# Router beside the LayerNorm of the last three tiles, token choice in two joined halves, last LayerNorm on VectorE alone

## The edit

1. The last group's LayerNorm leaves `output_projection`. `OutputRows`, its buffers and semaphores now live in a scope of their own that lasts until routing ends. `output_projection` goes up to the first two groups' pieces (`before_last`), and the generators of the last 20 pieces are handed to `routing` in `sides`, which calls them among the router's own instructions on SyncE, ScalarE and VectorE.
2. The router's tiles 0 to 5 come from H2 in DRAM into two of the buffers of the experts' weights (`raw`); tiles 6 to 8 are read from the LayerNorm's own buffer. The weights' first loads wait for the transposes of tile 5.
3. All quarters are copied out of PSUM by ScalarE, but for two of tile 8. The logits of all tiles stay in one bank; the softmax is done once for all nine tiles behind the last logits.
4. The choice among the 1024 runs over two halves of 512 in lanes 0 to 15 and 32 to 47 at once, 128 of each half in falling order. The second half's list is reversed, both are turned, and place by place the larger of the two is kept; these are the 128 largest of all.
5. The second LayerNorm is two `scalar_tensor_tensor` on VectorE for all entries, one per unit within the last expert; the sums of entries 2 to 5 move; entry 1 is stored before the loads of the last four units.

```diff
-def output_projection(nc, d):
+OUTPUT_GROUPS = [(0, 1, 2), (3, 4, 5), (6, 7, 8)]
+def output_projection(nc, d, rows, sides):
...
-            side.finish()
+            side.upto(rows.before_last)
...
-        h = s.sb("h", [P, 2, D])
+        h = [raw[:, i].rearrange("p k n -> p (k n)") for i in range(2)]
...
+            def reload(t):
                 sp.wait_ge(pe_t.sem, pe_t.at("t3", t - 2))
                 load(t)
+            sp.dma_start(ident[:], d["ident"]).then_inc(const_in, 16)
+            load(0)
+            sp.dma_start(rw[:].rearrange("p k e -> p (k e)"), d["router_w"]).then_inc(const_in, 16)
+            load(1)
+            sides["sync"].upto(done_before + 5)
...
+            for t in range(2, IN_DRAM - 1):
+                reload(t)
+            sides["sync"].upto(done_before + 7)
+            reload(IN_DRAM - 1)
...
+            sides["sync"].finish()
             sp.dma_start(rows[0][:, 1], d["H2"][0:P, :]).then_inc(rows[1], 16)
+            sp.wait_ge(pe_t.sem, pe_t.at("t3", IN_DRAM - 1))
             for n in range(NRAW):
                 load_unit(sp, d, raw, raw_in, n)
...
+                if t < IN_DRAM:
+                    pe.wait_ge(h_in[t % 2], 16 * (t // 2 + 1))
+                    src = h[t % 2]
+                else:
+                    pe.wait_ge(out_rows.dve_done, out_rows.at("h2", t))
+                    src = out_rows.x[:, t % out_rows.NX]
...
             copy(0)
+            sides["scalar"].upto(done_before + 4)
+            copy(1)
+            copy(2)
+            sides["scalar"].upto(done_before + 4 + out_rows.PER)
+            for t in range(3, IN_DRAM):
+                copy(t)
+            sides["scalar"].finish()
+            for t in range(IN_DRAM, NT):
+                copy(t)
+            act.wait_ge(shifted, 1)
+            act.activation(lg[:], lg[:], ACT.Exp).then_inc(powered, 1)
...
+            sides["vector"].finish()
...
+            link(dve.tensor_reduce(nmax[:], logit, AX.X, ALU.max, negate=True))
+            dve.tensor_tensor(lg[:], logit, each(nmax), ALU.add).then_inc(shifted, 1)
+            dve.wait_ge(powered, 1)
+            link(dve.tensor_reduce(ssum[:], lg[:], AX.X, ALU.add))
+            link(dve.reciprocal(ssum[:], ssum[:]))
...
+            dve.tensor_copy(aff_s[lower], ap_lo[lower])
+            link(dve.tensor_copy(aff_s[upper], ap_hi[upper]))
...
+            for rounds, cur, v, i in ((CAP_S // 8, aff_s, vals, idx), (CAP_C // 8, aff_c, vals_c, idx_c)):
                 for r in range(rounds):
+                    c8 = slice(8 * r, 8 * r + 8)
+                    link(dve.max(v[:, c8], cur[:]))
+                    link(dve.max_index(i[:, c8], v[:, c8], cur[:]))
+                    link(dve.match_replace(cur[:], v[:, c8], cur[:], -1.0))
...
+                    for n, src in enumerate((idx, vals)):
+                        link(dve.tensor_copy(pair[:, n], src[:]))
+                        link(dve.tensor_copy(pair[upper, n], src[upper][:, back]))
...
+            link(dve.tensor_copy(best[:], part(0, upper)))
+            link(dve.tensor_copy(gate_s[:], part(1, upper)))
+            link(dve.tensor_tensor(won[:], part(1, lower), gate_s[:], ALU.is_ge))
+            link(dve.tensor_tensor(gate_s[:], part(1, lower), gate_s[:], ALU.max))
+            link(dve.tensor_tensor(spare_e[:], part(0, lower), best[:], ALU.subtract))
+            link(dve.tensor_tensor(won[:], won[:], spare_e[:], ALU.mult))
+            link(dve.tensor_tensor(best[:], best[:], won[:], ALU.add))
...
-    NORMS = {12: 0, 14: 1, 20: 2, 22: 3, 23: 4}
-    ON_POOL, ON_DVE = (0, 1, 2, 4), (3, 5, 6, 7, CHOSEN, PROMPT)
+    NORMS = {12: (0, 0), 13: (0, 1), 14: (1, 0), 15: (1, 1), 19: (2, 0), 20: (2, 1), 21: (3, 0), 22: (3, 1), 23: (4, 0)}
...
-            for i in range(2):
-                last.affine(pool, i)
...
```

More of the change, by code:

```diff
@@ L2662, in _, with routing @@
                 side.upto(due[n])
-            side.finish()
-def routing(nc, d, keep, raw, raw_in, ident, rows):
+            side.upto(rows.before_last)
+def routing(nc, d, keep, raw, raw_in, ident, rows, out_rows, sides):
     idx_s, gate_s, row_c, gate_c, sel, idx_y = keep
+    HALF_S, TOP = TS // 2, 48
+    lower, upper = slice(0, E), slice(32, TOP)
+    IN_DRAM = out_rows.groups[-1][0]
+    done_before = out_rows.before_last
     with ExitStack() as stack:
@@ L2771, in copy @@
             def copy(t):
-                for q in (0, 2):
+                for q in range(4):
+                    if by_dve(t, q):
+                        continue
                     act.wait_ge(pe_t.sem, pe_t.at(f"t{q}", t))
@@ L2775, in copy @@
                         act.wait_ge(pe_l.sem, pe_l.at("logit", t - 2))
-                    act_c.done(act.activation(hT[:, t % 2, 4 * q:4 * q + 4, :].rearrange("p k t -> p (k t)"), tb[q][:], ACT.Copy), f"c{q}")
+                    act.activation(hT[:, t % 2, 4 * q:4 * q + 4, :].rearrange("p k t -> p (k t)"), tb[q][:], ACT.Copy).then_inc(act_c, 1)
             copy(0)
-            for t in range(NT):
-                if t + 1 < NT:
-                    copy(t + 1)
-                act.wait_ge(dve_g.sem, dve_g.at("max", t))
-                act_e.done(act.activation(lg[:], lp[:, 0:E], ACT.Exp, bias=nmax[:, 0:1], accum_out=ssum[:, 0:1]), "exp")
+            sides["scalar"].upto(done_before + 4)
@@ L2820, in _ @@
-            for rounds, lo, n, at_col in ((CAP_S // 8, TC, TS, 0), (CAP_C // 8, 0, TC, P)):
-                cur = affT[:, lo:lo + n]
-                for r in range(rounds):
-                    c8 = slice(at_col + 8 * r, at_col + 8 * r + 8)
-                    link(dve.max(vals[:, c8], cur))
-                    link(dve.max_index(idx[:, c8], vals[:, c8], cur))
-                    link(dve.match_replace(cur, vals[:, c8], cur, -1.0))
-            link(dve.tensor_copy(idxf[:], idx[:]))
-            dve.tensor_scalar(idxf[:, 0:P], idxf[:, 0:P], float(TC), None, ALU.add).then_inc(chosen, 1)
@@ L2834, in _ @@
                               ident[0:E, 0:E].unsqueeze(2).broadcast_to([E, E, E]), ALU.mult).then_inc(chosen, 1)
             dve.wait_ge(turned, 1)
[L2836 to L2838 removed]
+            part = lambda n, rows: tb[0][:, n * TOP + rows.start:n * TOP + rows.stop]
+            link(dve.tensor_copy(best[:], part(0, upper)))
+            link(dve.tensor_copy(gate_s[:], part(1, upper)))
@@ L3246, in _ @@
                         last.stats(act, *last.STATS[u])
-            for i in (5, 6, 7, last.CHOSEN):
+            last.stats(act, 5, 1)
+            for i in (6, 7, last.CHOSEN):
                 for v in range(2):
@@ L3326, in _ @@
                     if e == E - 1 and u in last.NORMS:
-                        last.norm(dve, last.NORMS[u])
+                        last.norm(dve, *last.NORMS[u])
             rows_y(E - 1, 1)
-            last.norm(dve, 5)
+            last.norm(dve, 4, 1)
+            for v in range(2):
+                last.norm(dve, 5, v)
             dve.wait_ge(last.x_in[last.CHOSEN], 16)
@@ L3333, in _ @@
             for i in range(6, 10):
-                last.norm(dve, i)
+                for v in range(2):
+                    last.norm(dve, i, v)
 def moe(nc, d):
     with ExitStack() as stack:
+        lasting = ExitStack()
+        out_rows, sides = OutputRows(nc, d, Scope(nc, lasting, "or", "right"), OUTPUT_GROUPS), {}
+        output_projection(nc, d, out_rows, sides)
         s = Scope(nc, stack, "moe")
@@ L3346, in moe @@
         rows = s.sb("rows", [P, 2, D]), s.sem("rows_in")
-        routing(nc, d, keep, raw, raw_in, ident, rows)
+        routing(nc, d, keep, raw, raw_in, ident, rows, out_rows, sides)
+        lasting.close()
         experts(nc, d, keep, raw, raw_in, ident, rows)
```

232 lines of the change are left out of this document (105 added, 127 removed).

## The program it belongs to

```python
x = layer_norm(ALPHA * x + gt1 * o, ln1_g[l], ln1_b[l])
h = x * (1 + sc2) + sh2
m = ec_moe(h, router_w[l], exp_w_gate[l], exp_w_up[l], exp_w_down[l])
x = layer_norm(ALPHA * x + gt2 * m, ln2_g[l], ln2_b[l])

def ec_moe(h, router_w, w_gate, w_up, w_down):
    cap = CAP_FACTOR * t // N_EXPERTS
    aff = jax.nn.softmax((h @ router_w).astype(F32), axis=-1)
    gates, idx = lax.top_k(jnp.swapaxes(aff, 1, 2), cap)
    xs = jax.vmap(lambda hb, ib: hb[ib])(h, idx)
    ...
```

## The kernel as it stood

| | us |
|---|---|
| median of 3 runs (4578.45 to 4580.89) | 4578.97 |
| profiled execution, its own time | 4585.06 |
| its span | 4583.3 |
| TensorE busy in the span | 4100.5 |
| VectorE busy | 2569.4 |
| ScalarE busy | 1888.6 |
| GpSimd busy | 484.7 |

### Its profile

How to read it: one execution, slowest core, us unless ns; L and a number is a source line. 1 busy time by engine, 2 the same in 40 slices (tenths; PEclk the granted TensorE clock), 3 DMA queues, 4 the chain that set the end, 5 groups by cost and what they waited for, 6 DMA issues and landing times. The chain is left out here.

```text
span 4583.3 us, 90341 instructions
## 1 busy us (share of the span) xinstructions
PE 4100.5 (89%) x39644; PEld 3423.8 (75%) x39644; DVE 2569.4 (56%) x3058; ACT 1888.6 (41%) x2358; POOL 484.7 (11%) x393
## 2 busy tenths in 40 slices
PE   7999999999957888899769995679999999999994
PEld 4899999999955566788558884657777777777773
DVE  3211244444454455566663765477666666677668
ACT  2111234333324455333333442145555555555556
POOL 1110011111110111101010000001100010001104
PEclk8999999999978999899879997589999999999997
DMA  9553333333346675433247663358988888888986
GB/s 320 191 191 104 88 112 105 117 113 104 102 132 197 221 238 175 129 96 102 90 146 257 245 216 147 141 177 295 300 296 291 292 290 301 293 295 299 301 306 254
DMA packets 598915, 924.32 MB, mean 202 GB/s; under 512 B 155680, under 2 KB 365180, under 8 KB 573420
## 3 DMA queue, kind: packets, MB, share of 16 engines
q1 hardware_dynamic: 560744, 847.42, 54.7%
q0 software_dynamic: 9360, 38.80, 3.3%
q10 hardware_dynamic: 28420, 32.33, 2.3%
HBM read 781.82 MB, written 136.60 MB: 200 GB/s over the span
## 5 line engine op out<-in xcount | busy, mean ns | idle before, releaser
L3261 DVE TENSOR_TENSOR ex_lo<-moe_raw,ex_hi 128x2048 fp32r<-128x2048 f32 x384 | 898.1, 2340 | 420.1 <-ACT ex_hi L3198 420.0
L3198 ACT ACTIVATE ex_hi<-moe_raw 128x2048 fp32r<-128x2048 f32 x384 | 735.7, 1916 | 600.8 <-PE ex_bank L3139 369.9
L881 PE MATMUL proj_acc<-proj_hH,feat_wH 128*128 128x384 f32 x2016 | 685.2, 340 | 10.7 <-DMA rf_up<-in_rw_up 7.4
L881 PE MATMUL proj_acc<-proj_hH,feat_wL 128*128 128x384 f32 x2016 | 676.0, 335 | 0.0
L881 PE MATMUL proj_acc<-proj_hL,feat_wH 128*128 128x384 f32 x2016 | 675.7, 335 | 0.0
L847 DVE TENSOR_TENSOR feat_wL<-proj_raw,feat_wH 128x1024 fp32r<-128x1024 f32 (+1 forms) x84 | 122.2, 1455 | 515.5 <-ACT feat_wH L812 515.4
L881 PEld LDWEIGHTS proj_acc<-proj_hH,feat_wH 128*128 128x128 f32 x2016 | 379.8, 188 | 16.7 <-DMA rf_up<-in_rw_up 7.8
L881 PEld LDWEIGHTS proj_acc<-proj_hL,feat_wH 128*128 128x128 f32 x2016 | 379.9, 188 | 0.0
L881 PEld LDWEIGHTS proj_acc<-proj_hH,feat_wL 128*128 128x128 f32 x2016 | 379.7, 188 | 0.0
L3139 PE MATMUL ex_bank<-ex_hi,ex_xH 128*128 128x512 f32 x1024 | 330.6, 404 | 25.0 <-DVE ex_lo L3261 23.3
L812 ACT ACTIVATE feat_wH<-proj_raw 128x1024 fp32r<-128x1024 f32 (+1 forms) x84 | 87.7, 1043 | 570.7 <-PE proj_acc L881 562.1
(11 more groups left out here) (532 smaller groups left out, 7027.7 us busy)
## 6 DMA issues: line engine op xcount, KB each, us to landing
moe_raw<-in_w_gate SPq DMA_DIRECT2D x256, 512.0 KB, 8.4
moe_raw<-in_w_up SPq DMA_DIRECT2D x256, 512.0 KB, 10.3
moe_raw<-in_w_down SPq DMA_DIRECT2D x256, 512.0 KB, 8.3
md_slab<-in_w_mod SPq DMA_DIRECT2D x64, 1024.0 KB, 5.4
op_wr<-in_w_out SPq DMA_DIRECT2D x96, 512.0 KB, 6.0
proj_raw<-in_w_in SPq DMA_DIRECT2D x82, 512.0 KB, 3.9
hid_ring<-in_w_mod SPq DMA_DIRECT2D x32, 1024.0 KB, 6.7
scratch_FEAT<-feat_out ACTq DMA_DIRECT2D x43, 576.0 KB
```

Source lines behind the costliest of these rows:

```text
L881: last = pe.matmul(acc[n % 2][:, g, 0:SEG], a[:, part, t, :], b[:, k, cols], start=k == 0 and j == 0, stop=k == KT - 1 and j == 2)
L3198: act.activation(hi[:, n % NS], raw[:, n % NRAW], ACT.Copy).then_inc(hi_made, 1)
L3261: dve.tensor_tensor(lo[:, n % NS], raw[:, n % NRAW], hi[:, n % NS], ALU.subtract).then_inc(lo_made, 1)
```

## Measured

Change in run time: -1.5%.

The changed kernel takes **4516.31 us** (median of 4 runs, 4503.45 to 4520.78), the kernel before in the same comparison 4578.71 (median of 4, 4574.75 to 4580.89): a ratio of 0.985, 95% interval 0.9837 to 0.9862. The forecast was 4512, range 4488 to 4534. The profiled execution took 4515.41 us, its span is 4513.6.

| from ... to | before, us | after, us | forecast |
|---|---|---|---|
| span's start ... last eviction | 2806.5 | 2808.3 | - |
| last eviction ... last logits | 129.5 | 93.3 | 91.5 |
| last logits ... first `MAX8` | 1.8 | 4.9 | 5.2 |
| first `MAX8` ... experts' first product | 68.6 | 46.2 | 46.2 |
| experts' first product ... last `ex_lo` | 1521.5 | 1515.1 | 1519.5 |

What follows compares the result with a forecast made beforehand. Bounds: a chain of LayerNorm, TensorE's router and VectorE's choice, then VectorE at the end. Savings 38 - 3.4 + 25.5 - 3.1 = 57.0 us, plus 10, together 67, gave a median of 4512 us, range 4488 to 4534.

Steps and rivals of the forecast that it cites:

- Start of the router: After the last eviction: first transposes at 2813.5, 43.8 us earlier, with the last group's LayerNorm running beside them.
- The router on TensorE: Router's nine tiles: last logits at 2898, the middle of two bounds, 38 us earlier than 2936; TensorE's clock mixed.
- lower bound: Router's earliest end: tiles as before, 78.7 us less 2.3 of softmax waits and 2.5 of its transposes; 2889 with a wait.
- upper bound: Router's latest end: all nine tiles at the lower clock, 10.35 us each, 93.2 us; 2908 with a wait.
- rival 2: Router: TensorE stays at 2.4 GHz and waits for tile 8's `h2`; ends about 2869, 29 us earlier; 4483 us, chance 0.08.
- Softmax, choice, joining: Between logits and experts: softmax behind the loop costs 3.4 us, choice in halves saves 25.5, joining the lists costs 3.1.
- rival 5: Token choice: 48 lanes cost three passes of 16, a round 6.84 us; slower, 4585 us; chance 0.02.
- Weights of the first experts: Their 16 loads, now behind the last stores, land by 2918, some 30 us ahead of need; cost nothing.
- The last LayerNorm: Second LayerNorm, in and behind the last expert: 10 us saved, between 4 and 14; prompt's chain gives back about 1.6.
- Sum: Whole kernel: 57.0 us saved ahead of the experts and 10 at the end, together 67.
- Rivals 3 and 4: Second LayerNorm gives nothing, 4522 us, chance 0.10; router does not run beside the LayerNorm, 4544 us, chance 0.05.
- rival 1: Router: TensorE stays at 1.2 GHz throughout, end at 2908, ten us given back; 4522 us, chance 0.20.

Runs made afterwards that it cites:

- run 5: Changed kernel with the router's logits multiplications moving 64 columns instead of 16: 4477.3 us; with 128 columns: 4480.37 us.
- Run 2: Changed kernel with only the token choice put back to one list, 16 lanes of 1024 without joining: 4536.1 us.
- run 3: Changed kernel with only the second LayerNorm put back as before, on VectorE and GpSimd: 4519.56 us, measured again 4523.71 us.
- Run 8: Changed kernel with ScalarE's sums for entries 3 to 5 of the last LayerNorm put back to their earlier places: 4510.26 us.
- run 7: Changed kernel with the prompt tile's load issued by SyncE between two stores instead of by ScalarE: 4511.1 us.
- run 1: The changed kernel measured again, unchanged: 4508.41 us, ratio 0.984 to the kernel before.
- run 6: 64-column logits in two kernels: the changed one with the LayerNorm finished ahead of the router, 4521.75 us; the kernel before, 4558.47 us.

## Review

### Why the prediction was right, and where it was not

- *Start of the router.* Right: first transposes at 2814.99 with an eviction 1.8 us later than in the profile before. VectorE waited 5.25 us for the sums of tile 6 (6 forecast), `h2` of tile 8 was done at 2872.44 (2864 to 2878), and TensorE did not wait for it.
- *The router on TensorE.* 93.3 us behind the eviction, 91.5 forecast between bounds of 82.5 and 101.5. The middle was near, its reason only in part: the clock rose at the first transposes as in the earlier trace rows and then never again, while the forecast left it mixed. Two of its terms were mis-sized and nearly cancel in the middle. Of the 2.3 us of waits taken off the lower bound, 1.13 lie behind the last logits (at 2937.11 in the kernel before), and the softmax's transposes there hold up what follows by 0.1 to 0.2 each, some 1.4 and not 2.5, so that bound was some 2.2 too low; the upper bound kept 10.35 us a tile, where without those transposes a tile measured 10.13. The step that fails is the reason against rival 2, that waits for copies would make TensorE idler and hold the clock down. TensorE was busy 49.61 of 50 us at 0.50, and run 5 held 2.4 GHz with the same waits to pass. The price of rival 2, 29 us off the forecast, was too small: its end lay 62.5 us behind the eviction, run 5's lies 58.0 behind it. The Trainium skill (TensorE: Matmul & The Clock Gate, Loop structure matters more than you think) says that whether products keep the full clock is decided by the loop nest, and gives products back to back as the good case; that stretch disagrees, and the measurement decides. The sentence of the Trainium skill on transposes (TensorE: Matmul & The Clock Gate, Part 4: PE-mode transpose), which the prediction set against the earlier trace rows, is about TensorE's transpose mode; the trace does not show whether these transposes run in it. In the changed kernel they too brought the clock: between 2814.99 and 2820 TensorE did nothing else.
- *Softmax, choice, joining.* Right to 0.3 us each: 3.1 more (3.4 forecast), 25.4 saved (25.5), 3.0 more (3.1). Lanes are free: a round of 2.29 us on 48 lanes, where rival 5 needed over 6.47. Run 2 confirms the pair together, 23.5.
- *Weights of the first experts.* The 16 loads were issued by 2893.85, and the experts' first product waited only for the end of the block, not for them: cost nothing, as forecast.
- *The last LayerNorm.* 9.8 us by run 3 against 10 forecast, but not where I put it: that the sum came out is luck, because two terms too favourable met one that was left out. Within the expert I left 2 us; measured 0, because ScalarE's earlier sums put a wait for entry 3's load ahead of a `hi`, a queue whose move I had not priced. Run 8 brings 2.8 back. Behind the expert the prompt's chain gave back 3.2 us and not 1.6. The term left out, from VectorE's last instruction to the span's end, brought 3.4: in the kernel before the span ended behind the store of the chosen rows and not behind VectorE's last instruction. That store is issued 33.1 us behind the last `ex_lo` where it was 42.2 before; run 7 shows that it bounds what is left.
- *Sum.* 55.6 ahead of the experts (57.0 forecast) and 9.6 behind them (10): 65.2 of 67. In the medians the gain was 62.4 us here and 75.2 in run 1, so the whole times tell the sum only to some 10 us. The other 4.5 us of the difference between the two profiles lie in stages that vary as much from run to run. Rivals 3 and 4 are excluded by runs 3 and 6, rival 5 by the round of 2.29 us; rival 1 is what the clock did from the second tile's logits on, and its time, 4522, was too late mostly by the first two tiles, which ran faster.

Open: why the granted clock stays up with 64 columns and falls with 16, why it fell with 64 in the last tile of the kernel before (run 6) and not behind the wait of 0.84 us in run 5, and why one execution of seven had it up longer. The runs show that it does, not by what it is decided.

### What to carry to other kernels

When two stages are put beside each other, the sum of their lengths stops counting and the longer one's own pace starts to: look at once at what that pace depends on, here the granted clock, which decided over 35 us where the overlap itself brought 42. A TensorE that is 99% busy at a granted clock of 0.50 is not at its limit; a product that moves more columns than it needs is cheap to try. And before a tail is shortened, list every chain that ends in it: here two chains ended within about one us of each other, and shortening one of them gave nothing.

### What the runs showed of the hardware

- TensorE stayed at 1.2 GHz for 75 us while busy without a gap (49.61 of 50 us at 0.50), with transposes and logits of 16 columns in turn; the same work with logits of 64 or 128 columns had 2.4 GHz from the first logits to the last, and the 32 products of a tile took 3.68 us (64) or 3.74 (128) instead of 3.64 at that clock. With 64 columns in the kernel before it fell to 1.2 GHz in the last tile, behind a wait of 1.13 us.
- `MAX8` cost by its columns and not by its lanes: 0.28 us on 16 x 128 and 1.22 on 16 x 1024, between which a straight line gives 0.68 for 512 columns; 0.69 on 48 x 512.
- GpSimd's indirect store took 0.98 us with VectorE idle and 2.52 to 2.90 beside VectorE's instructions on two tensors.
